# Feed-forward: x_hi and x_lo moved as one operand of 512 columns, halves added on VectorE

### What is the reference?

```python
S, D, D_FF = 256, 1024, 2816

def swiglu(x, w_in, w_out):              # w_in: 1024 x 5632, w_out: 2816 x 1024
    g, u = jnp.split(x @ w_in, 2, axis=-1)
    return (jax.nn.silu(g) * u) @ w_out

for i in range(2):
    ...                                  # attention, memory attention, layer norm
    x = layer_norm(ALPHA * x + swiglu(x, w_ffn_in[i], w_ffn_out[i]), ln_ffn_g[i], ln_ffn_b[i])
```

### What does the change do?

In chunks 2 to 10 of both layers the upper part of the weights meets a moving operand of 512 columns, the 256 of the upper and the 256 of the lower part of x, which now lie in one tensor. The two sums of the bank are added by VectorE into SBUF. The lower part of the weights meets the upper part of x, in the second half of the bank. A bank holds one `j`, so g and u take two banks each. Silu reads SBUF in place of PSUM.

```diff
@@ -433,7 +433,8 @@
     m.lo_b = [region(f"lo_b{i}", half, at, F32R) for i, at in enumerate(m.raw_b_at)]
     hi_at = [free_m + 2 * D, free_m, m.free + half, 0, half]
     m.hi_b = [region(f"hi_b{i}", half, at, F32R) for i, at in enumerate(hi_at)]
-    m.xT = [region(f"xT{i}", half, EARLY if i == 0 else None, F32R) for i in range(2)]
+    m.xT_both = region("xT", 2 * half, EARLY, F32R)
+    m.xT = [m.xT_both[:, i * half:(i + 1) * half] for i in range(2)]
     m.catT = [region(f"cat{i}", half, 4 * SLOT if i == 0 else None, F32R) for i in range(2)]
     m.pb_b = [region(f"p_b{i}", 512) for i in range(4)]
     m.ptb_b = [region(f"pt_b{i}", 512) for i in range(2)]
@@ -450,6 +451,7 @@
     m.bsb = region("bsb", 6 * P, side + 7312 + 2 * D)
     assert m.top <= EARLY
     m.sg = [region(f"sg{i}", 2 * S, side if i == 0 else None) for i in range(2)]
+    m.fs = region("fs", 2 * S)
     m.fT = [[region(f"f{i}{j}", 2 * S, mix if i + j == 0 else None, F32R) for j in range(2)] for i in range(3)]
     m.qb = region("qb", 6 * S, side)
     m.kb, m.vb = region("kb", 6 * S, mix), region("vb", 2 * WM)
@@ -2026,6 +2028,23 @@
                     last = pe.mm3(b.t[:, at], wh[:, c, k], wl[:, c, k], xh[:, c, :], xl[:, c, :], c + j == 0, c + j == KT)
             last.then_inc(*s["used_b"].up(i, name))
 
+        x_both = m.xT_both.rearrange("p (z c s) -> p c z s", z=2, c=KT)
+
+        def across_wide(name, part, n):
+
+
+            wh, wl, i = w.get(pe)
+            bs = [ps.take((*name, j), s["part"], (*part, j)) for j in range(2)]
+            pe.wait_ge(*s["xT"].of((n, 1, 1)))
+            for j, b in enumerate(bs):
+                k = slice(j * P, (j + 1) * P)
+                pe.wait_ge(*b.was)
+                for c in range(KT):
+                    pe.matmul(b.t[:, :].rearrange("p (z s) -> p z s", z=2), wh[:, c, k], x_both[:, c], start=(c == 0),
+                              stop=False)
+                    last = pe.matmul(b.t[:, S:2 * S], wl[:, c, k], xh[:, c, :], start=False, stop=(c == KT - 1))
+                last.then_inc(*(s["used_b"].up(i, (*name, j)) if j else s["used_b"].up((*name, j))))
+
         def onto_tile(wl_, banks, src, name, c0, t, begin, end, ready):
 
             wh, wl = wl_
@@ -2101,10 +2120,10 @@
 
             turn_f(layer, 0)
             for i in range(2, self.n_f):
-                across(("g", layer, i), s["silu"], n)
+                across_wide(("g", layer, i), ("g", layer, i), n)
                 if i == 2:
                     turn_f(layer, 1)
-                across(("u", layer, i), s["f"], n)
+                across_wide(("u", layer, i), ("u", layer, i), n)
                 if i < self.n_f - 1:
                     src, _, ready = part(i - 2)
                     onto(banks, src, name, 0, i == 2, ready)
@@ -2185,9 +2204,11 @@
             act.copy(dst, src.rearrange("p (t n) -> p t n", t=2) if tiles else src).then_inc(*s["evicted_b"].up(name))
 
         def silu(layer, i):
+            if i >= 2:
+                act.wait_ge(*s["part"].of(("g", layer, i, 1)))
+                act.activation(m.sg[i % 2], m.sg[i % 2], ACT.Silu).then_inc(*s["silu"].up(("g", layer, i)))
+                return
             act.wait_ge(*s["used_b"].of(("g", layer, i)))
-            if i >= 2:
-                act.wait_ge(*s["f_lo"].of((layer, i - 2)))
             act.activation(m.sg[i % 2], ps.of(("g", layer, i))[:, :], ACT.Silu).then_inc(*s["silu"].up(("g", layer, i)))
 
         def upper_f(layer, i):
@@ -2359,6 +2380,21 @@
                 dve.scalar_tensor_tensor(m.x3[:, t, k], m.z3[:, t, k], r2, m.gb[1][:, k], ALU.mult,
                                          ALU.add).then_inc(*s["x_b"].up((n, t, h)))
 
+        def part(name, layer, i, dst):
+
+            for j in range(2):
+                b = ps.of((name, layer, i, j))
+                at = slice(j * S, (j + 1) * S)
+                dve.wait_ge(*s["used_b"].of((name, layer, i, j)))
+                dve.tensor_reduce(dst[:, at], b[:, :].rearrange("p (z s) -> p s z", z=2), X, ALU.add).then_inc(
+                    *s["part"].up((name, layer, i, j)))
+
+        def times_wide(layer, i):
+            part("u", layer, i, m.fs)
+            dve.wait_ge(*s["part"].now())
+            dve.wait_ge(*s["silu"].of(("g", layer, i)))
+            dve.tensor_tensor(m.sg[i % 2], m.sg[i % 2], m.fs, ALU.mult).then_inc(*s["f"].up(("u", layer, i)))
+
         def times(layer, i):
             dve.wait_ge(*s["used_b"].of(("u", layer, i)))
             dve.wait_ge(*s["silu"].of(("g", layer, i)))
@@ -2381,8 +2417,10 @@
                 split()
                 if i == 2:
                     lower_f(layer, 1)
+                dve.wait_ge(*s["f_lo"].of((layer, i - 2)))
+                part("g", layer, i, m.sg[i % 2])
                 split()
-                times(layer, i)
+                times_wide(layer, i)
                 lower_f(layer, i)
                 if i < self.n_f - 1:
                     split()
```

### Where does the old version spend its time?

The page is one execution under the profiler, slowest core; times in us unless marked ns, Lnnn a source line. Parts: engine busy times, 40 slices in busy tenths (PEclk is TensorE's granted clock), DMA queues, the critical chain, the costliest instruction groups (busy, mean ns, idle before and its releaser), DMA issues.

```text
span 1746.9 us, 21383 instructions
## 1 busy us (share of the span) xinstructions
PE 1358.3 (78%) x9506; PEld 958.1 (55%) x9506; DVE 582.3 (33%) x752; ACT 415.6 (24%) x559; POOL 17.6 (1%) x60
## 2 busy tenths in 40 slices
PE   7988985776457555655566555689999999999998
PEld 7988842442122122212221222158999999899997
DVE  5566521001001100101010011047854466675444
ACT  4544420000000000000000000045534335443441
POOL 4000000000000000000000000000000000000000
PEclk9998987998878887888787788789999999999999
DMA  9532799999999999999999999995455654345560
GB/s 306 162 134 84 300 374 428 426 428 419 428 427 428 427 429 428 427 428 427 429 426 428 428 426 429 422 322 193 146 192 182 206 191 169 121 133 181 193 204 38
DMA packets 132076, 540.13 MB, mean 309 GB/s; under 512 B 8496, under 2 KB 90768, under 8 KB 108048
## 3 DMA queue, kind: packets, MB, share of 16 engines
q1 hardware_dynamic: 131968, 538.76, 77.9%
q10 hardware_dynamic: 16, 0.00, 0.0%
HBM read 537.69 MB, written 1.05 MB: 308 GB/s over the span
## 4 chain that ended last, share of the span: by engine, by line
PE 56%; DMA 35%; DVE 4%; ACT 2%; SPq 2%; issue 1%; DVEq 0%; ACTq 0%
DMA big<-in_w_dram 35%; PE bank L104 12%; PE bank L105 12%; PE bank L106 12%; PE bank L1710 8%; PE bank L1747 4%; SPq L95 2%; PE bank L567 1%; PE bank L1061 1%; PE bank L530 1%; PE bank L1665 1%; PE bank L1672 1%; DVE lo L265 1%; PE bank L1687 1%; ACT hi L258 0%
## 5 line engine op out<-in xcount | busy, mean ns | idle before, releaser
L1710 PE MATMUL bank<-big,xe 128*32 128x512 f32 x1984 | 277.6, 723 | 259.0 <-DMA big<-in_w_dram 259.0
L1710 PEld LDWEIGHTS bank<-big,xe 128*32 128x32 f32 x1984 | 77.2, 131 | 457.5 <-issue 457.5
L312 DVE TENSOR_TENSOR lo_b<-raw_b,hi_b 128x2048 fp32r<-128x2048 f32 x90 | 205.7, 2290 | 146.4 <-ACT hi_b L298 146.4
L1810 DVE TENSOR_TENSOR x<-bank,x 128x512 f32<-128x512 f32 x60 | 41.5, 691 | 528.0 <-PE bank L1654 528.0
L104 PE MATMUL bank<-xT,hi_b 128*128 128x256 f32 x752 | 213.9, 285 | 0.0
L106 PE MATMUL bank<-xT,lo_b 128*128 128x256 f32 x752 | 212.9, 283 | 0.0
L105 PE MATMUL bank<-xT,hi_b 128*128 128x256 f32 x752 | 212.9, 283 | 0.0
L298 ACT CAST hi_b<-raw_b 128x2048 fp32r<-128x2048 f32 x91 | 173.1, 1904 | 41.3 <-PE bank L106 41.3
L1747 PE MATMUL bank<-big,gT 128*32 128x512 f32 x944 | 131.9, 714 | 55.9 <-DMA big<-in_w_dram 55.9
L104 PEld LDWEIGHTS bank<-xT,hi_b 128*128 128x128 f32 x752 | 144.3, 192 | 2.9 <-issue 2.0
L105 PEld LDWEIGHTS bank<-xT,hi_b 128*128 128x128 f32 x752 | 144.3, 192 | 0.6
(11 more groups left out here) (329 smaller groups left out, 2037.1 us busy)
## 6 DMA issues: line engine op xcount, KB each, us to landing
big<-in_w_dram SPq DMA_DIRECT2D x191, 2048.0 KB, 20.4
raw_b<-in_w_ffn_in_dram SPq DMA_DIRECT2D x44, 1024.0 KB, 5.1
raw_b<-in_w_ffn_out_dram SPq DMA_DIRECT2D x22, 1024.0 KB, 5.0
raw<-in_w_in_dram SPq DMA_DIRECT2D x16, 1024.0 KB, 9.5
raw_b<-in_b_w_in_dram SPq DMA_DIRECT2D x10, 1024.0 KB, 5.4
raw_b<-in_w_mix_out_dram SPq DMA_DIRECT2D x8, 1024.0 KB, 6.1
raw_b<-in_a_w_in_dram SPq DMA_DIRECT2D x7, 1024.0 KB, 12.2
raw<-in_w_out_dram SPq DMA_DIRECT2D x4, 1024.0 KB, 4.9
```

The lines of the kernel that those rows point to most:

```text
L312: dve.tensor_tensor(self.lo[i % NRAW], self.raw[i % NRAW], self.hi[i % NH].bitcast(F32), ALU.subtract).then_inc(*self.s_lo.up(i))
L1710: last = pe.matmul(hb.t[32 * e:32 * e + 32, :], xe[:, k, 32 * e:32 * e + 32], each[e][k // 4][:, k % 4 * 512:(k % 4 + 1) * 512], start=(k ...
L1810: dve.tensor_tensor(xs, ps.of(("combine", q, t, h))[:, :], xs, ALU.add).then_inc(*s["m_x"].up((q, t, h)))
```

### What were the times without the change?

| | us |
|---|---|
| median of 3 runs | 1748.32 (1747.61 to 1749.07) |
| the profiled execution's own time | 1748.18 |
| span of its profile | 1746.9 |
| mean granted TensorE clock | 0.888 |
| TensorE (PE) busy | 1358.3 (78%) |
| VectorE (DVE) busy | 582.3 (33%) |
| ScalarE (ACT) busy | 415.6 (24%) |

### Did it help?

Change in run time: -0.16%.

The changed kernel took 1744.71 us (median of 11 runs, 1742.38 to 1747.24) beside 1747.61 us for the kernel before (11 runs): ratio 0.9984, 95% interval 0.9976 to 0.9992. That is 2.9 us, 1.4 to 4.2 by the interval, where 7.7 were forecast. The time lies in the stated range, near its upper end, but the forecast gain is more than twice the measured one. The two profiled spans, 1746.9 and 1744.9 us, differ by 2.0 us. TensorE started g of the first changed chunk (chunk 2 of the first layer) at 1270.6 us before and at 1271.4 us after, 0.8 us later, though nothing had changed up to there. What an edit is worth is therefore read from the stages behind it, and a median of whole runs only backs it up.

What follows compares the result with a forecast made beforehand. TensorE was taken to set the time where the change acts, with VectorE's added sums hidden behind it. The saving of 7.7 us gave 1748.3 - 7.7 = 1740.6 us, range 1736 to 1745.

Steps and rivals of the forecast that it cites:

- the loss that the prediction weighed: Chunk matmuls: moving operand of two runs 2048 elements apart streams worse; at 0.04 us a piece, 1764 us; slower: chance 0.07.
- TensorE bounds the feed-forward chunks and its pace decides: From 1300 to 1350 us TensorE is busy all 50.00 us at clock 1.00, so only the matmuls' pace counts.
- Three of 256 cost 0.360 us, one of 512 and one of 256 cost 0.347; 576 x 0.0133 = 7.7 us: In g and u of the changed chunks, each of 576 triples saves 0.0133 us, 7.7 us, all on the path.
- The product onto the output is untouched: Matmuls onto the output start 0.227 us apart, 24 taking 5.4 us; no change to them was counted.
- The sums on VectorE stay behind TensorE: In each chunk VectorE gets 2.7 us more on 8.2, 11 us in 16.6 of TensorE, which never waits.
- the last f came in time: At a layer's end the last f comes after 2.7 us, perhaps 4; 5.4 us of matmuls stand before its use.

### Why the direction was right and the gain too large

The change brought 2.9 us in place of 7.7, a gain of 0.17%. The main cause: a matmul of 512 columns followed by one of 256, strictly in turn, took 0.353 us a pair, where the prediction had put 0.347 together from uniform streams. Of 13 ns expected on each of 576 pairs, 7 came. With the same matmuls issued two by two the pair took 0.348 us, and the kernel 1741.85 us against 1744.71. A gain of over 0.2% had been given a chance of 0.84, one within 0.2% a chance of 0.09; the loss that the prediction weighed was another one, an operand of two runs.

- *TensorE bounds the feed-forward chunks and its pace decides.* Right. From 1300 to 1350 us it was busy 50.00 of 50 us before and after, at a granted clock of 1.00, so neither the clock nor the transfers enter.
- *Three of 256 cost 0.360 us, one of 512 and one of 256 cost 0.347; 576 x 0.0133 = 7.7 us.* This is the step that failed. Each length was right in a stream of its own: 0.120 us for 256 columns, 0.227 for 512, and 0.227 again when all matmuls of the chunks were made 512 wide. In strict alternation the step after a 512 measured 0.236 us and the step after a 256 measured 0.117. g and u of a chunk fell from 11.51 to 11.29 us, 0.22 us in place of 0.43 (in the first changed chunk of each layer 0.30), so 18 chunks gave 4.2 us, not 7.7. The trace of the kernel before held a sign of it: behind matmuls of 256, the first five steps of the product onto the output average 0.232 us, and the 0.227 was read from the last nine.
- The "TensorE: Matmul & The Clock Gate" page of the Trainium skill, section "Back-to-back issue gap", puts the gap of isolated matmuls at full clock at N / 2.4 + 2.5 ns, 109 and 216 ns for 256 and 512 columns. By it the estimate of the gain would be 2.5 ns a triple, 1.4 us. This kernel has a weight load ahead of each matmul, and its traces show more: 120 and 227 ns, some 13.5 ns over the columns at 2.4 GHz, and 16.5 on average in strict alternation.
- *The product onto the output is untouched.* Not quite: it took 5.50 us in place of 5.467, 16 times, 0.5 us in all, with its first matmuls up to 0.24 us apart. This isn't VectorE's doing: with the sums left out it stayed at 5.50 us. It follows the order ahead of it: with the chunks' matmuls two by two it took 5.45 us, with all of them 512 wide 5.44.
- *The sums on VectorE stay behind TensorE.* Right inside the layers: they took 0.69 us each, as forecast, and TensorE never waited for a bank. Wrong at the end of the first layer. The prediction checked that the last f came in time, and it did. It did not follow the chain further, to the layer's norm, whose x TensorE transposes next. The last product of u follows the sums and started 1.3 us after TensorE's end of u, where it had been 0.2 us. From there to the norm it is 6.9 us in both kernels, through ScalarE's cast of f, a table load and a cast of weights, and VectorE's lower half of these weights. TensorE then waited 0.56 us for x, and this end took 18.1 us against 17.3. With the sums left out it took 17.3 us and the wait was gone. In the second layer nothing was lost: 21.9 us before and after. So VectorE's added work cost 0.8 us, a term that the prediction had put at nothing.
- *It ends slower if a moving operand of two runs streams worse.* It didn't. With the two runs laid side by side the pair stayed at 0.353 us and the time was 1744.86.

Together: 4.2 - 0.5 - 0.8 = 2.9 us, beside 2.9 measured; so close an agreement is partly luck, as the interval of the measured gain goes from 1.4 to 4.2 us. What in TensorE makes strict alternation slow is open. It isn't the operand's two runs, the change between upper and lower weights, or VectorE's reads of PSUM. Matmuls of 512 and 256 also write different regions of a bank, and no run here separates that from their size. The traces do show where the time goes: behind matmuls of 256 a stream of 512 needs about five steps to come down to 0.227 us, and in strict alternation it never gets there. That two by two is enough to avoid most of the loss was not expected and is not explained; a fixed price for each change of size would have left 0.350 to 0.351 us.

### What carries over to other kernels?

A pace read from a uniform stream holds for that stream; where a change mixes sizes of matmul, ask for the pace of the mix, and try another order of the same instructions (two by two here), which adds no work. Look in the trace before the change for the place where one size follows the other: its first steps show what the settled stream hides. Work added to an engine with slack is free only as long as no chain runs through it: besides the steady chunks, follow the chain behind the added work to the end of the stage, through the other engines too. Here the norm waits behind it. A count of instructions saved times the overhead of one is an upper bound until a trace shows the new sequence.

### What did the runs show of the hardware that was not expected?

- Matmuls of 512 and 256 columns one by one: 0.353 us a pair; two by two: 0.348; eight by eight: 0.348 to 0.349; the sum of the uniform paces: 0.347.
- A stream of 512 columns starts slower behind matmuls of 256: the first five steps averaged 0.232 us behind a uniform stream of 256, the first ten 0.233 behind strict alternation, then 0.227. Behind matmuls of 512 there was no slow start. The first step of 256 columns behind a 512 was the shortest, 0.113 us, then 0.120.
- A moving operand in two runs of 256 columns, 2048 elements apart, streams as fast as one of 512 side by side: 0.227 us in the kernel with all matmuls of 512. The "SBUF — State Buffer" page of the Trainium skill, section "Door 1: The DMA port swizzle (why `[64,N]` ≈ `[32,N]`)", says that consecutive accesses to one line of 16 bytes run at full bandwidth and that an access that crosses to a new line pays a penalty. A run of 256 columns of 4 bytes uses its lines in full, so two such runs cross hardly more lines than one of 512 does, and the traces agree.
